# Both u units of a chunk ahead of its v units in the up projection of a hybrid decoder trunk

**Trace summary.** The page is one execution under the profiler, slowest core; times in us unless marked ns, Lnnn a source line. Parts: engine busy times, 40 slices in busy tenths (PEclk is TensorE's granted clock), DMA queues, the critical chain, the costliest instruction groups (busy, mean ns, idle before and its releaser), DMA issues.

```text
span 333.3 us, 4452 instructions; the slowest of 8 cores (331.4 to 333.3 us)
## 1 busy us (share of the span) xinstructions
PE 318.6 (96%) x1637; PEld 216.4 (65%) x1637; DVE 244.8 (73%) x348; ACT 205.4 (62%) x261; POOL 18.6 (6%) x22
## 2 busy tenths in 40 slices
PE   8999999999999999987999999999999999999991
PEld 8888876887887676654667666545545535555760
DVE  0597589668663985888788887979579848485973
ACT  2585659665443468663767776435378666566664
POOL 1005000000000000000620000000220000000000
PEclk9999999999999999997999999999999999999998
DMA  7999999043031999969996788917999999999401
GB/s 143 299 313 305 341 322 344 30 126 106 20 128 61 317 322 322 302 211 313 319 326 205 219 252 285 310 59 247 315 316 346 356 339 339 338 345 355 142 0 31
DMA packets 13168, 81.41 MB, mean 244 GB/s; under 512 B 1564, under 2 KB 2012, under 8 KB 4315
## 3 DMA queue, kind: packets, MB, share of 16 engines
q1 hardware_dynamic: 13147, 81.13, 75.3%
HBM read 80.86 MB, written 0.26 MB: 243 GB/s over the span
## 4 chain that ended last, share of the span: by engine, by line
PE 83%; DVE 10%; issue 3%; ACT 3%; DVEq 0%; POOL 0%; ACTq 0%; POOLq 0%
PE acc L747 11%; PE acc L748 10%; PE acc L749 10%; PE acc L927 6%; PE out L927 4%; PE out L785 3%; PE out L1090 3%; PE turn L967 3%; PE score L946 2%; PE score L943 2%; PE acc L756 2%; DVE lo_h L1368 2%; PE acc L757 1%; DVE w_lo L1368 1%; PE out L747 1%
## 5 line engine op out<-in xcount | busy, mean ns | idle before, releaser
L1368 DVE TENSOR_TENSOR w_lo<-raw,w_hi 128x2048 fp32r<-128x2048 f32 (+1 forms) x31 | 65.8, 2127 | 19.4 <-ACT w_hi L1131 18.5
L1131 ACT ACTIVATE w_hi<-raw 128x2048 fp32r<-128x2048 f32 (+1 forms) x31 | 54.7, 1771 | 24.7 <-PE acc L749 12.2
L1259 ACT ACTIVATE p_f<-p_f,top 68x512 f32<-68x512 f32 x24 | 17.4, 724 | 18.6 <-DVE top L1534 18.1
L747 PE MATMUL acc<-w_hi,hw_hi 128*68 128x512 f32 x68 | 27.7, 408 | 0.0
L748 PE MATMUL acc<-w_hi,hw_lo 128*68 128x512 f32 x68 | 27.3, 402 | 0.0
L1368 DVE TENSOR_TENSOR lo_more<-raw_more,w_hi 128x2048 fp32r<-128x2048 f32 x9 | 20.6, 2289 | 4.5 <-ACT w_hi L1131 3.9
L749 PE MATMUL acc<-w_lo,hw_hi 128*68 128x512 f32 x56 | 22.0, 393 | 0.0
L1131 ACT ACTIVATE w_hi<-raw_more 128x2048 fp32r<-128x2048 f32 x9 | 17.2, 1910 | 3.1 <-PE acc L749 1.7
L1368 DVE TENSOR_TENSOR w_lo<-raw,hi_x 128x2048 fp32r<-128x2048 f32 (+1 forms) x8 | 17.2, 2153 | 0.7 <-ACT hi_x L1131 0.2
L1131 ACT ACTIVATE hi_x<-raw 128x2048 fp32r<-128x2048 f32 (+1 forms) x8 | 14.5, 1810 | 3.3 <-PE acc L749 3.3
L1531 DVE CUSTOM_DVE_ANT_0 p_f<-score,alibi 68x512 f32<-68x512 f32 x16 | 11.0, 687 | 5.7 <-PE score L1069 3.1
(11 more groups left out here) (371 smaller groups left out, 784.3 us busy)
## 6 DMA issues: line engine op xcount, KB each, us to landing
raw<-units SPq DMA_DIRECT2D x38, 1024.0 KB, 11.4
raw_more<-units SPq DMA_DIRECT2D x15, 1024.0 KB, 11.3
raw_h<-units SPq DMA_DIRECT2D x8, 1024.0 KB, 10.5
raw_x<-units SPq DMA_DIRECT2D x6, 1024.0 KB, 13.2
raw<-units SPq DMA_DIRECT2D x6, 512.0 KB, 13.3
raw_last<-units SPq DMA_DIRECT2D x2, 1024.0 KB, 11.9
x_t<-xt SPq DMA_DIRECT2D x3, 580.0 KB, 13.1
w_sb<-w SPq DMA_DIRECT2D x2, 512.0 KB
```

Source lines behind the costliest of these rows:

```text
L747: pe.matmul(to, hi, whi, start=first, stop=False)
L1131: return act.activation(dst, src, ACT.Copy, **kw)
L1259: act.activation(p, p, ACT.Exp, scale=slope(i), bias=top[:, i:i + 1], accum_out=sums[:, i:i + 1]).then_inc(exp_done, 1)
L1368: dve.tensor_tensor(lo_of(n)[:, part], raw_of(n)[:, part], hi_of(n)[:, part].bitcast(F), ALU.subtract).then_inc(w_lo_done, 1)
```

**Timings so far.**

| what | value |
|---|---|
| time, median of 3 runs (lowest, highest) | 335.56 us (335.35, 350.01) |
| the profiled execution: its own time, span of its slowest core | 335.11 us, 333.3 us |
| spans of the eight cores | 331.4 to 333.3 us |
| busy: TensorE, VectorE, ScalarE, GpSimd | 96%, 73%, 62%, 6% |
| TensorE busy from 245 to 305 us | 10.00 us of each 10 us |
| DMA share from 245 to 305 us | 0.99 to 1.01 |
| DMA share from 215 to 225 us, from 225 to 235 us | 0.34, 0.80 |
| granted TensorE clock from 195 to 325 us | 1.00 |

**Computes.**

```python
x = x + mix @ w_o[l]
h2 = rmsnorm(x, norm_ffn_g[l])
u, v = jnp.split(h2 @ w_up[l], 2, axis=-1)
u = causal_dwconv(u, ffn_conv_w[l])            # three taps along the sequence
x = x + (jax.nn.silu(u) * v) @ w_down[l]
return rmsnorm(x, norm_final_g)
```

**Modification.** Three things change. In chunks 1 to 4 the order u, v, u, v becomes u, u, v, v; chunk 0 and the last, narrow chunk keep theirs. The turn of u now stands behind the chunk's last v unit, and the turn of v behind the last u unit of the next chunk, with the gate one unit behind it. And since three loads that fill fresh slots are found by the names of units, they move with them: ("up", "v", 1, 0) is now unit 47 instead of 46, and ("up", "u", 2, 1) unit 50 instead of 51. The load of `xw`, the rows that the residual adds, stands behind the former.

```diff
@@ weight_units
     for c, w in enumerate(UP_W):
-        units += [("up", side, c, h) for h in range(2 * w // CH) for side in "uv"]
+        halves = range(2 * w // CH)
+        units += [("up", side, c, h) for h in halves for side in "uv"] if c == 0 else [("up", side, c, h) for side in "uv" for h in halves]
         if c >= DOWN_LAG:
             units += down[c - DOWN_LAG]
@@ schedule
             put(first, u + 1, ("turn", "u%d" % c), ("taps", c), ("conv", c))
             put(first, u + 2, ("turn", "v%d" % c), ("silu", c), ("gated", c), ("gated_hi", c), ("gated_lo", c))
             continue
-        put(first, u + 2, ("turn", "u%d" % c), ("taps", c))
-        put(before, u + 2, ("conv", c))
-        put(first, u + 3, ("turn", "v%d" % c))
-        put(before, u + 3, ("silu", c))
-        put(first, u + 4, ("gated", c), ("gated_hi", c))
-        put(before, u + 4, ("gated_lo", c))
+        at = max(u + 2, v)
+        put(first, at, ("turn", "u%d" % c), ("taps", c))
+        put(before, at, ("conv", c))
+        put(before, at + 1, ("silu", c))
+        at = UNIT_NO["up", "u", c + 1, 2 * UP_W[c + 1] // CH - 1]
+        put(first, at, ("turn", "v%d" % c))
+        put(first, at + 1, ("gated", c), ("gated_hi", c))
+        put(before, at + 1, ("gated_lo", c))
```

**Estimate beforehand.** The prediction took TensorE to bound the kernel where the change acts. It summed 335.6 - 0.25 (passes saved) + 0.2 (waits) to 335.5 us, no change, range 334.0 to 337.2 us, with 0.95 on within 2%.

**Outcome.** Slower: a run takes 2.9% more time than it did.

The changed kernel takes 344.94 us, median of four runs, against 335.63 us for the kernel before in the same comparison: 1.0286 times the time, 95% interval 1.0251 to 1.0321. It is slower, where no change was forecast. The span of the slowest core grew from 333.3 to 342.6 us, by 9.3 us.

A forecast was written before the change was run, and what follows sets the result against it.

The forecast's parts named there:

- the new order of units neither gains nor loses on TensorE: Up projection on TensorE: products, their number and sizes stay, only their order changes; sum 335.5 us, no change.
- 0.25 us of gain for eight passes: Chunks 1 to 4 each lose one fp32r to float32 pass and one back; 0.03 us allowed for each of eight.
- xw lands near 234 to 235 us and costs up to 0.5 us: Residual add: 2.3 MB at 340 GB/s from about 227 us; add wants xw at 234.41 us; TensorE loses up to 0.5 us.
- The strongest way to slower: xw lands near 240 us instead of 234.4, TensorE stands still for 5 us: 340.5 us; slower was given 0.03.
- 13 us from issue to landing: Time that loads in a full queue take; applied to xw in the slower case, it gives a landing near 240 us.
- the splits come in time: Up projection: four high buffers are refilled during the u units' 6.9 us and the dn units, so TensorE should not wait.
- the later units, 2 us late, cost nothing: Loads behind xw come about 2 us later but are issued many units ahead; no cost put on them.

**Why the prediction was wrong.**

The main cause: the load of xw, the rows that the residual adds, is tied by name to a unit that the change moves from 46 to 47. Unit 46 then has to wait for a used slot until 226.01 us, all loads are issued in one order, and so xw is issued at 226.86 us instead of 209.91. It lands at 240.1 us, where the add wanted it at 234.4. TensorE stands still for 4.9 us and then works at half its clock for another 5.5 us. With the load positions alone, put into the kernel before, the time is 344.3 us, 1.0260 of before; with the loads put back in the changed kernel it is 1.0038 of before, and with xw alone issued early 1.0078.

- **That the new order of units neither gains nor loses on TensorE** held. The sum allowed 0.25 us of gain for eight passes between fp32r and float32 that fall away. With the loads put back, and the turns, taps and gate of chunk 4 too, u, u, v, v takes 1.0000 (0.9985 to 1.0014) of the time before: the interval, half a microsecond to either side, doesn't tell 0.25 us from nothing. Nor did the splits come late up to chunk 3: from the end of the first u unit to the start of chunk 3 the two kernels take the same time within 0.02 us, once the turn of v that comes later is reckoned in. At the end one did, as told below under the tail.
- **That xw lands near 234 to 235 us and costs up to 0.5 us** is the step that failed. Its position in the order was read rightly, its landing 5 to 6 us too early. The sum was 2.3 MB, for the two units and xw, at 340 GB/s from 227 us. In the trace of the changed kernel the queue moved 25 GB/s from 226 to 228 us and then 260 to 324 GB/s in each 2 us (last two columns: DMA share and GB/s):

```profile
226.00:228.00 2.00, 2.00 (x10) 1.22 (x9) 1.97 (x2) 0.58 (x1) 0.00 (x0) 1.00 0.10 25
228.00:230.00 2.00, 2.00 (x13) 1.05 (x12) 2.00 (x2) 0.74 (x2) 0.00 (x0) 1.00 0.93 311
230.00:232.00 2.00, 2.00 (x10) 1.21 (x9) 1.85 (x3) 1.99 (x3) 0.00 (x0) 1.00 0.92 283
232.00:234.00 2.00, 2.00 (x10) 1.23 (x9) 1.68 (x1) 0.97 (x1) 0.00 (x0) 1.00 1.02 324
234.00:236.00 2.00, 2.00 (x10) 0.97 (x8) 0.00 (x0) 0.00 (x0) 0.00 (x0) 1.00 0.99 293
236.00:238.00 2.00, 0.10 (x1) 0.00 (x0) 0.00 (x0) 0.00 (x0) 0.00 (x0) 1.00 1.02 266
238.00:240.00 2.00, 0.00 (x0) 0.00 (x0) 0.00 (x0) 0.00 (x0) 0.00 (x0) 0.93 0.94 260
```

  By these rows as many bytes as the two units and xw have were in near 235.7 us (an estimate); so the lower rate explains about 1 us of the error. Up to 240 us the queue had moved about 3.5 MB, so some 1.1 MB of the units issued behind xw, from 228.77 us on, came in ahead of its last byte, and that is the larger part. Taking a load's landing as the bytes ahead of it divided by the rate assumes that it is served in order and at the full rate, and neither held.
- **Why xw is slow of its own** shows in the kernel before, where it was the last load in the queue and nothing ran beside it. The stretches of that trace (last two columns: DMA share and GB/s):

```profile
218.00:218.50 0.50, 0.50 (x2) 0.14 (x1) 0.00 (x0) 0.00 (x0) 0.00 (x0) 1.00 0.20 82
218.50:219.00 0.50, 0.50 (x3) 0.14 (x1) 0.00 (x0) 0.00 (x0) 0.00 (x0) 1.00 0.26 107
219.00:219.50 0.50, 0.50 (x4) 0.30 (x3) 0.29 (x1) 0.00 (x0) 0.00 (x0) 1.00 0.24 98
219.50:220.00 0.50, 0.50 (x4) 0.31 (x3) 0.47 (x2) 0.00 (x0) 0.00 (x0) 1.00 0.28 115
220.00:220.50 0.50, 0.50 (x4) 0.31 (x3) 0.50 (x1) 0.00 (x0) 0.00 (x0) 1.00 0.20 82
```

  For over 2 us the 16 DMA engines are busy for about a quarter in the mean, at some 100 GB/s: at that rate the 272 KB of xw take about 2.8 us, not the 0.8 us that 340 GB/s give (both estimates from these rows and the size). The Trainium skill, "DMA: Bandwidth & Descriptors", section "Why a DMA increments its semaphore by 16 and not by 1", says that a load is spread over the largest number of engines, up to 16, that divides the slowest dimension of both its sides; for 68 rows that is 4. The share of 0.20 to 0.28 agrees. By that, and if the two units ahead are spread evenly over all 16, each of the four engines has 64 KB of either unit and 68 KB of xw to move; at a sixteenth of the 290 GB/s of the stretches from 228 to 240 us that takes 11 us, to near 239 us (an estimate; measured 240.1). That this is why later units overtook xw is argued, not shown: no run here loaded xw in another shape.
- **The strongest way to slower** that the prediction named was this one, a late xw and a stall of 5 us, at 340.5 us. The stall was sized rightly, 4.9 us, but held for unlikely. That its 13 us from issue to landing came so near the measured 13.2 is in part luck: they were taken from loads of 1 MB, and on the eight cores of this run xw takes 11.5 to 14.2 us. Two more terms were missing. The first is the clock: after the stall the granted clock was 0.50, and the turn, six products and the first u unit took 2.7 us more. On the eight cores these products took 1.4 to 2.8 us more, and not more behind a longer stall: 2.8 us behind the one of 3.1 us on core 6, 1.7 us behind the one of 5.8 us on core 3. With 21 idle products put into the wait the clock stayed at 1.00, the first u unit took 3.43 us again, and the time fell from 1.0286 to 1.0204 of before. The Trainium skill, "TensorE: Matmul & The Clock Gate", section "What's actually happening", says that the clock has these two levels and is set by how busy TensorE has lately been; the trace agrees.
- **The tail** is the second missing term, 1.2 us; the prediction held that the splits come in time, and put no wait there. The gate of chunk 4 now stands behind the narrow v unit, not behind the narrow u unit. On VectorE that puts it behind one more split, and since ScalarE's part of the gate stands ahead of the taps of chunk 5 in the one list, these, the copy of v and the next rounding start later too. TensorE's wait there for a split of a dn unit grew from 0.3 to 0.9 us, and one of 0.5 us for the copy of v came to it. With the loads put back, giving chunk 4's turns, taps and gate their old places took the ratio from 1.0038 to 1.0000 and the first of the waits back to 0.3 us; the second was gone. The run moved them together, so that it was the gate among them is read from the timelines of VectorE and ScalarE, not shown by a run of its own.
- **That the later units, 2 us late, cost nothing** was too easy. With xw alone issued early, and units 46 and 47 still at 226 us, the ratio was 1.0078, above the 1.0038 with all loads put back, and ScalarE waited 2.1 us for a unit near the end. In the changed kernel itself no such wait shows.

**What to carry to other kernels.**

Where loads are issued in one order and some hang on names or positions of others, a reordering of the work is a reordering of the loads: read off, for every load that moves, its new issue time, and set its landing beside the time of its first reader. Take the time from issue to landing from rows of loads that met a queue as full, not from bytes over the peak rate, and look at a narrow load by itself: its DMA share while it runs alone tells how much of the full rate it gets. A stall of TensorE of some microseconds has to be priced with the slow products behind it, here 2.7 us on 4.9, and 1.4 to 2.8 us over the eight cores.

**What the runs showed of the hardware.**

The granted clock fell while TensorE stood still, to a mean of 0.85 in the stretch from 239 to 240 us and 0.50 from 240 us, after it had stopped at 236.1 us, and it stayed at 0.50 well into full work: from 240.98 us, when work came back, to about 246.5 us. The kernel with only the load positions changed shows the same, 0.50 from 240 to 246 us with a stop near 236.3 us. On all eight cores of the changed kernel the clock fell to 0.50 within stalls of 3.1 to 5.8 us. And a load of 68 rows, while nothing ran beside it, had a DMA share of 0.20 to 0.28 and some 100 GB/s, so that its 272 KB cost about 2.8 us, in which nearly 1 MB comes in at the 340 GB/s of a full queue (an estimate from these figures).
